# A hybrid decoder layer on one core: row units placed anew around the turns of the stream, a group's entry and the first front's second block

## What was changed

In group 1 the stage `kr` (the rotary key's projection) and `hT` (the turned stream, before the cross queries) get one row unit less each, and `nT` (the normalised stream, before the expert queries) gets two where it had none, so the number of units is the same. In groups 1 to 3, TensorE and VectorE do the last of `hT`'s units after they have turned the stream and not before. At the entry of groups 2 and 3, ScalarE does one unit between the squares and the root, and VectorE does two units, not one, before it scales the input. In the first front's second block, ScalarE does the three units that stood before and after the copies of the normalised stream all after them.

```diff
-FEWER = {"x": 3, "gc": 1, "hx": 1, "gb": 1, "wo": 1, "pT": 1, "nT": 2, "oT": 1, "ps": 1}
+FEWER = {"x": 3, "gc": 1, "hx": 1, "gb": 1, "wo": 1, "kr": 1, "hT": 1, "pT": 1, "oT": 1, "ps": 1}
...
-            def enter(g):
+            def enter(g, work=None, units=0):
                 act.wait_ge(x_in, 16 * (g + 1))
                 for b in range(HB):
                     act.drain()
                     act.activation((junk if g else first_junk)[:], (xs if g else h)[:, b, :], ACT.Square, accum_out=ss[:, b:b + 1])
+                take(work, units)
                 act.drain()
                 root(std[:, 0:HB], ss[:, 0:HB], D).then_inc(root_set, 1)
 
             def front(g, work):
+                first = min(1, ROOMS[g]["x"])
                 if g > 1:
-                    enter(g)
+                    enter(g, work, first)
                 if g:
-                    take(work, ROOMS[g]["x"])
+                    take(work, ROOMS[g]["x"] - (first if g > 1 else 0))
...
                     block_squares("cb", 1, 8, 16, 1.0, 0)
-                    take(work, 1)
                     for i in range(2, 4):
                         turned_out("nT", i, T)
-                    take(work, 2)
+                    take(work, 3)
                     block_queries_out(1)
...
-                take(work, ROOMS[g]["hT"])
+                take(work, ROOMS[g]["hT"] - 1)
                 for i in range(2 * HB):
                     turn_stream(i)
+                take(work, 1)
                 emptied(pe, g, "hT", 2 * HB - 1)
...
-                    first = min(1, ROOMS[g]["x"])
+                    first = min(2, ROOMS[g]["x"])
                     take(work, first)
                     if g > 1:
                         scale_x(g)
...
-                take(work, ROOMS[g]["hT"])
+                take(work, ROOMS[g]["hT"] - 1)
                 for i in range(2 * HB):
                     turned_h(i)
+                take(work, 1)
                 inverse(12, HB, 3)
```

## The computation

```python
h = h + mixer_block(rmsnorm(h, g_mix), ...)          # out projection w_o
h = h + memory_xattn(rmsnorm(h, g_x), rmsnorm(mem, g_mem), w_xq, w_xkv, w_xo)
# PEER, xb = rmsnorm(h, g_ffn), experts eb chosen by two top-16 lists
u_sel = jnp.take(u_experts, eb, axis=0)
a = jax.nn.gelu(jnp.einsum('td,thkd->thk', xb, u_sel)) * gb
v_sel = jnp.take(v_experts, eb, axis=0)
out = jnp.einsum('thk,thkd->td', a, v_sel)
return rmsnorm(h + out, g_final)
```

## Where the time went without the edit

| | |
|---|---|
| median of three runs | 3232.66 us (3222.03 to 3233.22) |
| profiled execution, own time | 3230.31 us |
| its span | 3228.5 us |
| busy: TensorE, VectorE, ScalarE, GpSimd | 80%, 71%, 42%, 37% |
| DMA engines' time for the gathers (software queue) | 81.5% |
| mean rate of DMA, best of the page's 40 slices | 385 GB/s, 421 GB/s |
| moved | 1242 MB, 1074 MB of it expert rows |
| chain that ended last | DMA 38%, TensorE 30%, VectorE 15%, ScalarE 6% |

### Profiler output for the unedited kernel

The page is one execution under the profiler, slowest core; times in us unless marked ns, Lnnn a source line. Parts: engine busy times, 40 slices in busy tenths (PEclk is TensorE's granted clock), DMA queues, the critical chain, the costliest instruction groups (busy, mean ns, idle before and its releaser), DMA issues.

```text
span 3228.5 us, 29822 instructions
## 1 busy us (share of the span) xinstructions
PE 2592.5 (80%) x8412; PEld 1463.7 (45%) x8412; DVE 2284.8 (71%) x4811; ACT 1360.1 (42%) x3649; POOL 1206.9 (37%) x1051
## 2 busy tenths in 40 slices
PE   8998899778887888877887888887988666666666
PEld 7666566344544554544544454553545222222222
DVE  1324778777668676887768767888677877687765
ACT  1222534673533434853533434773443433333333
POOL 0001343433433434343434434334344444444443
PEclk9999999889989999898999999888999898989888
DMA  5455999999999999999999999999999999999998
GB/s 223 162 202 206 350 412 419 412 412 390 416 390 419 391 416 408 401 393 394 420 418 421 403 420 401 391 385 396 404 417 420 421 416 421 421 413 410 421 421 335
DMA packets 189237, 1242.22 MB, mean 385 GB/s; under 512 B 22032, under 2 KB 31248, under 8 KB 44176
## 3 DMA queue, kind: packets, MB, share of 16 engines
q0 software_dynamic: 147456, 1073.81, 81.5%
q1 hardware_dynamic: 40464, 162.32, 12.9%
q10 hardware_dynamic: 1152, 4.19, 0.3%
HBM read 1225.82 MB, written 18.61 MB: 385 GB/s over the span
## 4 chain that ended last, share of the span: by engine, by line
DMA 38%; PE 30%; DVE 15%; ACT 6%; issue 5%; POOL 3%; DVEq 2%; ACTq 1%; SPq 0%; POOLq 0%
DMA rows<-in_experts,idx 38%; PE ps L1130 11%; PE ps L1166 8%; DVE rows L1731 4%; DVE acc_v L1742 4%; POOL rows L755 3%; PE ps L1152 2%; ACT L905 1%; PE ps L1189 1%; PE ps L1203 1%; PE ps L1358 1%; PE ps L1113 1%; ACT probs L905 1%; PE ps L1411 1%; PE ps L1329 1%
## 5 line engine op out<-in xcount | busy, mean ns | idle before, releaser
L755 POOL DMA_INDIRECT rows<-in_experts,idx x1024 | 1203.1, 1175 | 1996.2 <-PE ps L1130 965.7
L1130 PE MATMUL ps<-rows,diag 128*128 128x512 f32 x2732 | 1439.3, 664 | 466.1 <-ACT diag L806 439.9
L1731 DVE CUSTOM_DVE_ANT_0 rows<-rows,hn 128x1024 f32<-128x1024 f32 x1024 | 1235.7, 1223 | 606.8 <-DMA rows<-in_experts,idx 586.3
L1130 PEld LDWEIGHTS ps<-rows,diag 128*128 128x128 f32 x2732 | 544.1, 210 | 1173.1 <-ACT diag L806 653.8
L795 ACT ACTIVATE gelu<-dots 128x1 f32<-128x1 f32 x1024 | 206.7, 202 | 1381.5 <-DVE dots L1731 1364.3
L1166 PE MATMUL ps<-T,wbuf 128*128 128x256 f32 x1920 | 459.1, 392 | 34.4 <-DVE T L1800 12.5
L1166 PEld LDWEIGHTS ps<-T,wbuf 128*128 128x128 f32 x1920 | 376.4, 197 | 146.4 <-issue 59.8
L1742 DVE SCALAR_TENSOR_TENSOR acc_v<-rows,weight,acc_v 128x1024 f32<-128x1024 f32 x341 | 436.9, 1281 | 0.6 <-ACT weight L799 0.6
L799 ACT ACTIVATE weight<-gelu,gate 128x1 f32<-128x1 f32 x1024 | 301.7, 295 | 74.0 <-issue 2.4
L806 ACT ACTIVATE diag<-ident,weight 128x128 f32<-128x128 f32 x683 | 274.3, 402 | 59.4 <-PE ps L1130 2.7
L1152 PE MATMUL ps<-wbuf,T 128*128 128x512 f32 x416 | 192.3, 604 | 9.2 <-issue 6.8
(11 more groups left out here) (221 smaller groups left out, 1974.6 us busy)
## 6 DMA issues: line engine op xcount, KB each, us to landing
wbuf<-in_w_conv SPq DMA_DIRECT2D x24, 1024.0 KB, 10.2
wbuf<-in_w_o SPq DMA_DIRECT2D x16, 1024.0 KB, 10.7
wbuf<-in_w_pq SPq DMA_DIRECT2D x16, 1024.0 KB, 9.7
rows<-in_experts,idx POOLq DMA_INDIRECT x1024, 13.0
wbuf<-cross_a SPq DMA_DIRECT2D x12, 1024.0 KB, 12.1
wbuf<-cross_b SPq DMA_DIRECT2D x12, 1024.0 KB, 9.2
wbuf<-in_w_cq SPq DMA_DIRECT2D x8, 768.0 KB, 10.7
wbuf<-in_w_ckvr SPq DMA_DIRECT2D x8, 576.0 KB, 13.1
```

The costliest lines, as they stand in the source:

```text
L755: pool.indirect_dma_start(out=rows[n % RR][:], out_offset=None, in_=w["experts"][:, :], in_offset=bass.IndirectOffsetOnAxis(ap=idx[:, b % ...
L1130: mm = pe.matmul(ps[:, 6 + half, :], diag[:, m % DIAGS, :], rows[n % RR][:, D + half * HALFC:D + (half + 1) * HALFC], start=(k == 0), stop ...
L1731: dve.tensor_tensor_reduce(out=rows[n % RR][:, 0:D], in0=rows[n % RR][:, 0:D], in1=hn[:, b % 3, :], scale=1.0, scalar=0.0, op0=ALU.mult, o ...
```

## Timing with the edit

Run time went down by 0.53%.

| | before | after |
|---|---|---|
| median of seven runs | 3227.87 us (3222.03 to 3233.22) | 3212.38 us (undisturbed runs 3204.46 to 3216.93) |
| ratio | 1 | 0.9947, 95% interval 0.9937 to 0.9958 |
| second comparison, the same kernels | 3230.26 us | 3210.58 us, ratio 0.9937 (0.9925 to 0.995) |
| profiled execution, own time | 3230.31 us | 3213.23 us |

The change takes 17 us off (0.0053 x 3227.87), and 20 us in the second comparison. One of the first seven executions, the one with a profile, ran at a mean granted clock of 0.554 and took 4220.88 us; the profile here is of an execution of the second comparison at the clock of before (0.921 against 0.917).

The account below looks back on a forecast made before the run. Transport of the expert rows was taken to bound the kernel, with DMA at about 421 GB/s while the ring turns. Terms: 4 (nT) + 5 (hT) + 2 (first front) - 2 (units moved) = 9 us less, so 3222 us, within 3207 to 3236.

Parts of the forecast that it names:

- DMA's rate is what counts: Whole kernel: transport of expert rows bounds it, about 421 GB/s while the ring turns; stretches below that are lost for good.
- the ring of eight buffers: Buffers for gathered expert rows; the change was forecast to give back time where they ran dry beside the places touched.
- The step that failed: Around hT in three groups: losses of 5.0, 5.3 and 3.3 us, of which 5 of 13.6 us were taken as gain.
- Two mechanisms: At hT: a unit behind the turn fills TensorE's 4.82 us wait, and VectorE reaches the turned stream a unit earlier.
- Units at group 1's nT: Group 1's nT: GpSimd waits 15.14 us, the stretch loses 5.9 us; two units should give back about 4 us.
- The 2 us: Group 1's kr and hT: the units that leave them were guessed to cost 2 us.
- The rival's time of 3238 us: Group 1 dry at kr, twice the guessed loss there and nothing gained at hT: about 3238 us; slower had 0.08.
- The first front's second block, forecast at 2 us: First front: TensorE waits 4.28 us for ScalarE's copies behind a unit; the stretch loses 5.4 us, 2 taken.
- The entries, counted as nothing: Entries of groups 2 and 3: their changed units were counted as nothing in the sum.
- the prediction's rival: Front's steps stand behind units waiting for gathers, the front ends later, group 1 runs dry at kr; slower had 0.08.
- the discount at hT: Around hT: part of the loss put down to VectorE's own choice of experts, so 5 of 13.6 us counted.
- The likeliest band: Whole kernel: a change within 0.5%, given a chance of 0.67.

## Afterwards

### Why the prediction was right, and short by half

The main cause of the measured 17 to 20 us is the turn of the stream (hT): with one row unit put behind it and not ahead of it, and nothing else changed, the kernel took 3220.07 us against 3230.26, 9.4 us less (ratio 0.9971, 0.996 to 0.9982). With only VectorE's half of that edit it took 3213.01 us against 3228.7, 14.2 us less (ratio 0.9956, 0.9944 to 0.9968); the two intervals overlap, so VectorE's half carries what can be measured of it. The other parts alone gave 4.5 us (two units put at group 1's nT, one each taken from kr and hT), 3.5 us (ScalarE's units behind its copies in the first front) and nothing (one unit more ahead of the scaling at the entries of groups 2 and 3). With the whole turn the four sum to 17.4 us, as much as the whole change; but each is known to some 3 us only, so that the parts add up is not shown.

- That DMA's rate is what counts, and that the gain is to be read from stretches below 421 GB/s at the places touched, was right. DMA leads the chain with 38% before and after; what changed is where the ring of eight buffers ran dry. About hT the three stretches of 50 us went from 379, 376 and 393 GB/s to 420, 420 and 421. They are at 417 to 421 in each of the three kernels that have VectorE's half of the turn, and at 367 to 395 in the four that lack it.
- The step that failed is the size taken there: of a loss of 13.6 us the prediction took 5, as "part of the loss is VectorE's own choice of experts". With the turn alone the three stretches ran at 420, 420 and 421 GB/s, so all of the loss came back in that trace (an execution of 3215.6 us, against 3230.31 for the traced one of before), and the medians show 9.4 us. VectorE had as much work there as before (33.52 us of 50 in group 2, taken at the same stage, against 33.51): its work was not what held the rows. The order of its program was.
- Two mechanisms were given for it as one: a unit that fills TensorE's wait of 4.82 us, and VectorE's copies a unit earlier. The second is enough. With VectorE's half alone the copies in group 2 began at 1500.10 us and not at 1504.55, TensorE's wait fell to 1.00 us, and the next matmuls on gathered rows began 6.5 us earlier, at 1506.45 for 1512.95; the gather that waited for those matmuls began at 1508.60 and not at 1515.10. On top of that the filling adds nothing that can be measured. What TensorE's half does by itself stays open, as it was not run.
- Units at group 1's nT, forecast at 4 us, less 2 us for the places that gave them up: the units alone gave 4.5 us (1.6 to 7.8), so both fit. GpSimd's wait of 15.14 us came down to 6.24. The rate about nT cannot give the size: it was 372 GB/s over 50 us before and 401 with the units, but 378 to 403 in four kernels without them. The 2 us were a guess without a row. With the units alone group 1 does not run dry at kr (421 GB/s from 450 to 500 us, as before); in the one trace of the whole change the 50 us behind, from 500 to 550, run at 400 GB/s for 420, a loss of 2.4 us whose cause is open. The rival's time of 3238 us does not follow from its own terms: 4 us at nT and 2 in the first front, less twice 2, still leave 2 us of gain, about 3229 us.
- The first front's second block, forecast at 2 us: 3.5 us measured, with an interval that reaches no change. TensorE's wait for ScalarE's copies went from 4.28 to 0.68 us, the mechanism that was forecast, and the 70 us about it run at 357 GB/s for 339, which is 3.0 us.
- The entries, counted as nothing, gave nothing (ratio 1.0, 0.9992 to 1.0009), but by luck: with the entries alone changed the dip behind group 2's entry shrank by 3.0 us (384 to 402 GB/s over 70 us) and that behind group 3's grew by 3.0 us (397 to 376 over 60 us), so two effects cancelled. In group 2 VectorE's added unit fills a wait for the root (3.73 us, now 1.48); in group 3 it waits for gathered rows, and the scaling begins 7.1 us after the root and not 0.3. That is the mechanism of the prediction's rival, a front's step behind a unit that waits for its gathers, at a place where the prediction did not look for it.

So direction and range held, and the main place did; the likeliest time, 3222 us, was 10 us too high, above all by the discount at hT; some 3 us of it are the time of before that it started from (3231 us, where seven runs have 3227.87). The likeliest band did not come: the gain is 0.53% and 0.63%, and the prediction gave 0.67 to a change within 0.5% and 0.25 to more (the intervals are 0.42 to 0.63% and 0.50 to 0.75%).

### What to carry to other kernels

Where several in-order engines each weave the same background work into a stage, ask of each hand-over which engine arrives last, and put that engine's background unit behind the hand-over; an engine with slack may wait there (VectorE idled 4.94 us), for its wait cost less than the one that it took from TensorE. The reverse holds as well: a unit put ahead of a hand-over pays only where the engine would have waited there anyway; at the entries the same added unit gained some 3 us in one group and lost some 3 us in the next. When a stretch runs below the rate of the transport and an order of work on one engine is the visible reason, count its whole loss as what may come back unless a row shows a second cause. Price each place by the rate of the transport about it before and after, with the window moved along with the stage, and hold it against the traces of other kernels that leave the place alone: one such dip, at group 1's nT, varied between 372 and 403 GB/s over 50 us without any change there. Run the parts alone: here four parts together gave 0.5 to 0.6%, and one of them nothing in sum.

### What the runs showed of the hardware

A wait of TensorE was paid for twice. Of the kernel before and of the one with VectorE's half, the windows of 4 us about group 2's first cross queries (granted clock is the third number from the end); first before:

```profile
1503.00:1507.00 4.00, 0.00 (x0) 0.00 (x0) 4.00 (x8) 0.90 (x3) 0.94 (x1) 0.75 1.02 424
1507.00:1511.00 4.00, 3.92 (x9) 3.20 (x10) 3.81 (x21) 0.20 (x2) 0.00 (x0) 0.50 1.01 420
1511.00:1515.00 4.00, 4.00 (x13) 2.58 (x12) 4.00 (x7) 2.66 (x10) 0.00 (x0) 0.90 0.99 414
1515.00:1519.00 4.00, 4.00 (x17) 2.87 (x16) 3.93 (x16) 0.33 (x1) 1.97 (x2) 1.00 0.60 193
```

and with VectorE's half of the turn:

```profile
1503.00:1507.00 4.00, 4.00 (x18) 3.35 (x19) 3.93 (x11) 1.80 (x6) 0.41 (x1) 1.00 1.00 416
1507.00:1511.00 4.00, 4.00 (x14) 2.20 (x13) 3.89 (x16) 0.82 (x3) 2.15 (x3) 1.00 1.02 424
```

Behind the idle 4.82 us the granted clock was 0.50, the lower of the two levels (1.2 GHz of 2.4), and 16 matmuls took 6.04 us; behind a wait of 1.00 us it was 1.00, and they took 3.72 us. So 4.82 us of waiting cost 2.3 us more. The Trainium skill's page "TensorE: Matmul & The Clock Gate", Part 1, says that "the default state is throttled, and activity releases the throttle"; the two rows agree. The gathers slowed only later: DMA was full until 1515 us, fed by the gathers already issued (GpSimd issued none from 1507 to 1515), and fell to 193 GB/s in the 4 us behind.

This core moves 420 to 421 GB/s for 50 us at a time when the ring is fed. The Trainium skill's page "HBM Reference", under its specifications, gives about 425 GB/s for a core that streams alone; the trace agrees.
